# Attention with queries on partitions: value products against 65 columns, 72 rows in every score product, one transfer for the pooling tables

### What is the reference?

```python
proj = rmsnorm(x, norm_mix_pre) @ w_in                 # q | k | v | u, 512 columns each
q, k = rope(q), rope(k)
# each query attends to its own block of 256 keys (causal inside it) and to the 3 fully past
# blocks with the largest q . mean(k over block)
p = softmax(masked(q @ k.T) * 64 ** -0.5)              # per head
y_attn = p @ v
# trailing means over 2/4/8/16 tokens minus the token, per-group linear map, bias, scale
y_pool = (einsum('bsgi,gio->bsgo', mean_w(u) - u, w_pool) + b_pool) * pool_scale
mix = concat([y_attn, y_pool]) @ w_out
x = x + rmsnorm(mix, norm_mix_post)
# then a gated MLP with a depthwise causal conv of width 3, 2816 wide
x = x + rmsnorm(conv_ffn(rmsnorm(x, norm_ffn_pre)), norm_ffn_post)
```

### Which lines change?

`VA` holds for each tile and head 64 values and one column of ones (65 used columns of 66). The value product has 128 queries of `PT` as weights and these 65 columns as moving data, so a score tile of 512 queries takes four products; the result has queries on partitions, four blocks of 65 columns in one PSUM bank, and the denominator is the last column of a block. VectorE inverts 4 columns and multiplies; per pair of heads four 128x128 transposes on TensorE and one copy bring the result into `HY`. `PT` has 8 buffers instead of 4. All score products have 72 rows; rows 64 to 71 of groups 0 and 1 are zeroed by VectorE, and the block indicators are loaded after attention of group 1. Pooling matrices and `w_pool` come in one transfer, laid out on the host, issued after x tile 5 instead of 7. Two VectorE operations can also be placed on ScalarE.

```diff
-        VA = b16v(aVA, 6144).rearrange("p (t r n) -> p t r n", t=NT, r=4)
+        VA = b16v(aVA, 4224).rearrange("p (t h n) -> p t h n", t=NT, h=H)
+        yb = [b16v(aVA + 5184 + i * 256, 256).rearrange("p (q n) -> p q n", q=4) for i in range(2)]
...
+        def zero_rows(a, name, deps=()):
+            op("dve", lambda e: e.memset(MEM[64:72, a:a + 2048], 0.0), wr=[buf(name)], deps=deps, n=1650)
...
-                op("pe", lambda e, h=h, kt=kt, c0=c0, p=p, pb=pb: e.matmul(
-                    bk[pb.ids[0]][:, c0:512], lhsT=VA[:, kt, h // 2, 64 * (h % 2):64 * (h % 2) + 128], rhs=PT[p][:, c0:512],
-                    start=(kt == 0), stop=(kt == nkt - 1)),
-                   rd=[buf("PT%d" % p), VA_b[kt], buf("VAones%d" % (kt // 8))], n=512 - c0, **W(kt == 0, pb.b[0]))
+                for qb in range(c0 // 128, 4):
+                    op("pe", lambda e, h=h, kt=kt, qb=qb, p=p, pb=pb: e.matmul(
+                        bk[pb.ids[0]][:, qb * 65:qb * 65 + 65], lhsT=PT[p][:, qb * 128:qb * 128 + 128], rhs=VA[:, kt, h, 0:65],
+                        start=(kt == 0 and qb == 0), stop=(kt == nkt - 1)),
+                       rd=[buf("PT%d" % p), VA_b[kt], buf("VAones%d" % (kt // 8))], n=128, **W(kt == 0 and qb == 0, pb.b[0]))
...
-                    op("dve", lambda e, pb=pb, r=r, d0=d0: e.transpose(out=tden[r][d0:d0 + 64, :], in_=bk[pb.ids[0]][d0:d0 + 64, :]),
-                       rd=[pb.b[0]], wr=[tb])
...
+                    op("dve", lambda e, r=r, pv=pv: e.reciprocal(out=rec[:, r, :], in_=pv()[:, :, 64]),
+                       rd=[pb.b[0]], wr=[rcb], n=4, kind="x8")
+                    op("dve", lambda e, r=r, k=k, pv=pv: e.tensor_tensor(
+                        out=yb[k][:, :, 64 * r:64 * r + 64], in0=pv()[:, :, 0:64],
+                        in1=rec[:, r, :].unsqueeze(2).to_broadcast([128, 4, 64]), op=ALU.mult),
+                       rd=[pb.b[0], rcb], n=256, **W(r == 0, ybb))
+                    if r == 1:
+                        tu = Use(HI4)
+                        for qb in range(4):
+                            op("pe", lambda e, qb=qb, k=k, tu=tu: e.transpose(
+                                out=bkh[tu.ids[0]][:, qb * 128:qb * 128 + 128], in_=yb[k][:, qb, :], identity=ident),
+                               rd=[ybb, buf("cst")], n=128, slack=0.3, **W(qb == 0, tu.b[0]))
...
+                        sc.either(dict(act=lambda e, dst=dst, src=src: e.copy(out=dst, in_=src()),
+                                       dve=lambda e, dst=dst, src=src: e.tensor_copy(out=dst, in_=src())),
+                                  512, dict(dve="x2"), rd=tu.b, wp=[yT_b[G]])
...
-        dma("pool", "c2", [(poolA, poolA_d), (wpool, w_pool_d.rearrange("g i o -> i g o"))], wr=[buf("poolc")],
-            deps=[x7], nbytes=600000, cast=True)
+        dma("pool", "c2", [(b16v(aPL, 1024), poolc_d)], wr=[buf("poolc")], deps=[xsrc[5][1].w[-1]], nbytes=1048576, cast=True)
```

More of the change, by code:

```diff
@@ L352, in build @@
     w_down_d = din("w_down", [DFF, D])
-    w_pool_d = din("w_pool", [4, 128, 128])
     gains_d = din("gains", [3, 128, D])
@@ L361, in build @@
     blk_d = din("blkind", [8, S])
-    poolA_d = din("poolA", [128, 3, 4, 128])
+    poolc_d = din("poolc", [128, 2048])
     idtri_d = din("idtri", [128, 2, 128])
@@ L405, in build @@
         stg = [[b16v(aST + i * 512 + s * 256, 256) for s in range(2)] for i in range(3)]
-        tden = [f32v(aGP + i * 512, 512) for i in range(2)]
         g_fpost = f32v(aGP, 1024)
@@ L411, in build @@
         diffs = [b16v(aPL + 2304 + i * 256, 256) for i in range(2)]
-        PT = [b16v(aPT + i * 256, 256) for i in range(4)]
-        rinv = [f32v(aPT + 1024 + i * 512, 512) for i in range(2)]
+        PT = [b16v(aPT + i * 256, 256) for i in range(8)]
         wu = [b16v(a, 1024).rearrange("p (c n) -> p c n", c=8) for a in (aPL, aPL + 1024, aQT, aQT + 1024, aPT, aPT + 1024)]
@@ L422, in build @@
         mhalf = sm[:, 144:145]
+        pbs = sm[:, 148:152]
         aMK = carve(192)
@@ L428, in build @@
         kmD = b16v(carve(64), 64).rearrange("p (g s h j) -> p g s h j", g=2, s=2, h=4)
-        rec = f32v(carve(32), 32).rearrange("p (i j) -> p i j", i=2)
+        rec = f32v(carve(32), 32).rearrange("p (i j) -> p i j", i=8)
         gcol = f32v(carve(8), 8)
@@ L469, in build @@
         op("act", lambda e: e.activation(out=sm[:, 145:146], in_=mhalf, func=AF.Exp), rd=[buf("mhalf")], wr=[buf("tl")], n=1)
+        def zero_rows(a, name, deps=()):
+            op("dve", lambda e: e.memset(MEM[64:72, a:a + 2048], 0.0), wr=[buf(name)], deps=deps, n=1650)
+        zero_rows(aQT, "QTm0")
+        zero_rows(aKT, "KTind0")
         ones = float(np.array([0x3F803F80], np.uint32).view(np.float32)[0])
         def va_ones(half, deps=()):
-            op("dve", lambda e: e.memset(MEM[:, aVA + 3072 * half:aVA + 3072 * half + 3072].rearrange(
-                "p (a n) -> p a n", n=96)[:, :, 32:64], ones), wr=[buf("VAones%d" % half)], deps=deps, n=1024)
+            op("dve", lambda e: e.memset(MEM[:, aVA + 2112 * half:aVA + 2112 * half + 2112].rearrange(
+                "p (a n) -> p a n", n=33)[:, :, 32:33], ones), wr=[buf("VAones%d" % half)], deps=deps, n=64)
         va_ones(0)
@@ L490, in build @@
         for i in range(3):
-            xsrc[4 + i] = (f32v(aVA + 3072 + 1024 * i, 1024), buf("x%d" % (4 + i)))
+            xsrc[4 + i] = (f32v(aVA + 2112 + 1024 * i, 1024), buf("x%d" % (4 + i)))
         xsrc[7] = (f32v(aGP, 1024), buf("x7"))
@@ L558, in prep_norm @@
             rb = rsqrt(0, tt)
-            op("dve", lambda e: e.tensor_scalar(out=xn[xi], in0=xa, scalar1=rs[0][:, tt:tt + 1], scalar2=None, op0=ALU.mult),
-               rd=[xab, rb], wr=[xb], n=1024, kind="x2")
+            sc.either(dict(
+                dve=lambda e: e.tensor_scalar(out=xn[xi], in0=xa, scalar1=rs[0][:, tt:tt + 1], scalar2=None, op0=ALU.mult),
+                act=lambda e: e.activation(out=xn[xi], in_=xa, func=AF.Copy, scale=rs[0][:, tt:tt + 1])),
+                1024, dict(dve="x2", act="sb"), rd=[xab, rb], wr=[xb])
             return lambda: transposes(tt, xb, hT_b[tt], xi, 0.0 if tt < 4 else 0.8)
@@ L680, in vu1, with src @@
             if s == 0:
[L681 to L689, removed]
+                dst = VA[:, tt, :, 0:64]
+                def src():
+                    return bk[u.ids[0]].rearrange("p (h n) -> p h n", h=H)
+                sc.either(dict(act=lambda e: e.copy(out=dst, in_=src()), dve=lambda e: e.tensor_copy(out=dst, in_=src())),
+                          512, rd=u.b, wr=[VA_b[tt]])
             else:
@@ L694, in vu1 @@
                           512, rd=u.b, wr=[buf("ur%d" % (tt % 5))])
+        op("pool", lambda e: e.tensor_tensor(out=pbs, in0=colp[:, 0:4], in1=colp[:, 4:8], op=ALU.mult), rd=[buf("c1")],
+           wr=[buf("pbs")], kind="one")
         def pool_mix(G):
@@ L714, in pool_mix @@
                    rd=[buf("df%d" % (g % 2)), buf("poolc")], wr=[b[1].b[0]])
[L715 to L718, removed]
+                dst = HY[:, 4 + g, G * 512:(G + 1) * 512]
+                sc.either(dict(
+                    dve=lambda e, g=g, b=b, dst=dst: e.tensor_scalar(
+                        out=dst, in0=bk[b[1].ids[0]], scalar1=colp[:, g:g + 1], scalar2=colp[:, 4 + g:5 + g],
+                        op0=ALU.add, op1=ALU.mult),
+                    act=lambda e, g=g, b=b, dst=dst: e.activation(
+                        out=dst, in_=bk[b[1].ids[0]], func=AF.Identity, scale=colp[:, 4 + g:5 + g], bias=pbs[:, g:g + 1])),
+                    512, dict(act="ptr", dve="ptr"), rd=[b[1].b[0], buf("c1"), buf("pbs")], wp=[yT_b[G]])
         def attn(G):
             nkt = 4 * G + 4
-            nr = 64 if G < 2 else 72
             its = [(h, kt) for h in range(H) for kt in range(nkt)]
@@ L733, in qk @@
                 u = qu[n]
[L734 to L737, removed]
+                op("pe", lambda e: e.matmul(bk[u.ids[0]][:, c0:512], lhsT=KT[kt // 4][0:72, h, (kt % 4) * 128:(kt % 4) * 128 + 128],
+                                            rhs=QT[G % 2][0:72, h, c0:512], start=True, stop=(nd < 0)),
+                   rd=[buf("KT%d_%d" % (kt // 4, h // 4)), buf("QT%d_%d" % (G % 2, h // 4)),
+                       buf("QTm%d" % (G % 2)), buf("KTind%d" % (kt // 4))], wr=u.b, n=512 - c0)
                 if nd >= 0:
@@ L746, in attn @@
                 c0 = max(0, kt - 4 * G) * 128
-                u, pb, p = qu[n], pu[h], n % 4
+                u, pb, p = qu[n], pu[h], n % 8
                 op("act", lambda e, c0=c0, u=u, p=p: e.activation(out=PT[p][:, c0:512], in_=bk[u.ids[0]][:, c0:512], func=AF.Exp,
@@ L757, in attn @@
                 if kt == nkt - 1:
-                    r = h % 2
-                    v0, d0 = 64 * r, 64 * (1 - r)
-                    tb, rcb, rib = buf("tden%d" % r), buf("rec%d" % r), buf("rinv%d" % r)
-                    op("dve", lambda e, pb=pb, r=r, d0=d0: e.transpose(out=tden[r][d0:d0 + 64, :], in_=bk[pb.ids[0]][d0:d0 + 64, :]),
-                       rd=[pb.b[0]], wr=[tb])
```

(46 more changed lines are left out.)

### What does the profiler show before the change?

One profiled execution on the slowest core, in us unless ns is written; L12 is line 12 of the kernel. 1 busy time (PEld: TensorE's weight loads), 2 busy tenths in 40 slices (PEclk: granted clock), 3 DMA queues, 4 the chain that ended last, 5 costly groups with the idle time before them and its releaser, 6 DMA issues.

```text
span 856.3 us, 13525 instructions; the slowest of 8 cores (851.1 to 856.3 us)
## 1 busy us (share of the span) xinstructions
PE 808.5 (94%) x4148; PEld 374.2 (44%) x4148; DVE 530.6 (62%) x747; ACT 414.5 (48%) x664; POOL 280.8 (33%) x312
## 2 busy tenths in 40 slices
PE   3898799999999999989999999999999999999995
PEld 1463234344445444444444444444444444444442
DVE  4958856674754647475777877432277777773322
ACT  4275158527778889873455544211144445442111
POOL 1530321221312454534565455510034444331000
PEclk9999899999999999999999999999999999999999
DMA  8992021111176433445677766823344444101221
GB/s 257 317 243 79 32 56 59 53 38 53 39 119 127 142 126 124 149 124 99 126 160 140 141 117 119 135 81 142 124 100 75 82 80 79 30 1 50 98 87 61
DMA packets 31573, 91.24 MB, mean 107 GB/s; under 512 B 4496, under 2 KB 10384, under 8 KB 30480
## 3 DMA queue, kind: packets, MB, share of 16 engines
q0 software_dynamic: 13216, 32.77, 23.3%
q1 hardware_dynamic: 18288, 57.62, 19.9%
HBM read 100.99 MB, written 16.78 MB: 138 GB/s over the span
## 4 chain that ended last, share of the span: by engine, by line
PE 86%; DVE 5%; issue 3%; DMA 2%; ACT 2%; POOL 1%; DVEq 0%; POOLq 0%; SPq 0%; ACTq 0%
PE ps L837 35%; PE ps L920 18%; PE ps L734 7%; PE ps L751 7%; PE ps L584 6%; PE ps L788 6%; PE ps L675 5%; DMA MEM<-w_pool 2%; PE ps L566 1%; PE ps L739 1%; DVE MEM L516 1%; DMA MEM<-x 1%; DVE MEM L590 1%; DVE MEM L766 0%; DVE MEM L769 0%
## 5 line engine op out<-in xcount | busy, mean ns | idle before, releaser
L837 PE MATMUL ps<-MEM 128*128 128x512 bf16 x1408 | 307.2, 379 | 1.2 <-DVE MEM L857 1.2
L837 PEld LDWEIGHTS ps<-MEM 128*128 128x128 bf16 x1408 | 137.4, 98 | 167.0 <-issue 3.4
L748 ACT ACTIVATE MEM<-ps 128x512 bf16<-128x512 f32 (+1 forms) x320 | 160.6, 535 | 81.6 <-PE ps L734 45.3
L847 ACT ACTIVATE MEM<-ps,MEM 128x1024 f32<-128x1024 f32 x88 | 105.8, 1202 | 143.6 <-PE ps L837 134.8
L920 PE MATMUL ps<-MEM 128*128 128x512 bf16 x704 | 152.3, 379 | 0.0
L850 DVE SCALAR_TENSOR_TENSOR MEM<-ps,MEM 128x1023 f32<-128x1023 f32 x88 | 112.8, 1281 | 57.1 <-ACT MEM L847 56.8
L873 POOL TENSOR_TENSOR MEM<-MEM 128x1024 bf16<-128x1024 f32 x44 | 103.7, 2357 | 120.4 <-DVE MEM L860 80.6
L853 DVE SCALAR_TENSOR_TENSOR MEM<-ps,MEM 128x1022 f32<-128x1022 f32 x88 | 112.7, 1281 | 8.5 <-DVE MEM L850 0.5
L734 PE MATMUL ps<-MEM 72*128 72x512 bf16 (+3 forms) x320 | 110.1, 350 | 1.8 <-ACT MEM L748 1.5
L751 PE MATMUL ps<-MEM 128*128 128x512 bf16 (+1 forms) x320 | 107.5, 349 | 0.4 <-DVE MEM L769 0.4
L920 PEld LDWEIGHTS ps<-MEM 128*128 128x128 bf16 x704 | 68.8, 98 | 83.1
(11 more groups left out here) (84 smaller groups left out, 713.2 us busy)
## 6 DMA issues: line engine op xcount, KB each, us to landing
MEM<-w_up_r POOLq DMA_DIRECT2D x44, 512.0 KB, 5.9
MEM<-x SPq DMA_DIRECT2D x32, 512.0 KB, 4.6
x1s<-MEM SPq DMA_DIRECT2D x16, 512.0 KB, 3.2
MEM<-x1s SPq DMA_DIRECT2D x16, 512.0 KB, 3.7
out<-MEM SPq DMA_DIRECT2D x15, 512.0 KB, 2.6
MEM<-w_down POOLq DMA_DIRECT2D x22, 256.0 KB, 6.6
MEM<-w_qk SPq DMA_DIRECT2D x4, 1024.0 KB, 15.5
MEM<-w_vu SPq DMA_DIRECT2D x4, 1024.0 KB, 20.8
```

Source lines behind the costliest of these rows:

```text
L748: op("act", lambda e, c0=c0, u=u, p=p: e.activation(out=PT[p][:, c0:512], in_=bk[u.ids[0]][:, c0:512], func=AF.Exp, scale=SCALE), rd=u.b, ...
L837: mm = op("pe", lambda e, c=c, half=half, pr=pr, ws=ws, tb=tb: e.matmul(bk[pr.ids[tb]], lhsT=wu[ws][:, c, half * 128:(half + 1) * 128], rh ...
L847: op("act", lambda e, pr=pr, ch=ch, ts=ts: e.activation(out=tA[ts], in_=ps(pr)[:, :], func=AF.Identity, scale=cwb[:, ch, 2:3], bias=cwb[:, ...
```

### What were the times without the change?

| | |
|---|---|
| time, median of 3 runs | 857.36 us (856.42 to 857.49) |
| profiled execution: its time / its span | 857.87 us / 856.3 us (slowest core) |
| TensorE busy / VectorE / ScalarE / GpSimd | 808.5 / 530.6 / 414.5 / 280.8 us |
| chain that ended last, by engine | PE 86%, DVE 5%, issue 3%, DMA 2%, ACT 2% |
| chain, score products (L734) and value products (L751) | 7% and 7% |
| exponentials (L748) | 320, busy 160.6 us |
| mean granted TensorE clock, cores 0 to 7 | 0.992 to 0.994 |

### Did it help?

The edit saved 4.5% of the run time.

The changed kernel takes 818.4 us (818.08 and 818.65) against 857.4 us: ratio 0.9546, 95% interval 0.9523 to 0.9569, or 39 us less. The forecast was 849.5 us.

What follows compares the result with a forecast made beforehand. The prediction took TensorE to bound the kernel (86% of the chain of waits). Its terms, -5 (value products) + 3.6 (transposes) - 4 (VectorE holes) - 2.6 (pooling wait), gave -8 us: 849.5 us, range 839 to 860.

Steps and rivals of the forecast that it cites:

- 3.6 for the transposes: Attention, end of each head pair: the 64 transposes back on TensorE cost 0.056 us each, adding 3.6 us.
- The 72 rows cost no columns: Score products on TensorE: using 72 rows throughout adds no columns; no time was credited or charged.
- So the load sets the pace and fewer columns buy little: Value products on TensorE: weight loads set 0.050 us per piece, 54 us for 1,088, saving about 5 us.
- half the columns would suggest 27: Value products on TensorE: the saving in us that halving columns would suggest, set against the forecast's 5 us.
- The wait for the pooling weights: TensorE's 2.63 us wait for the pooling weights should go, credited as 2.6 us saved.
- VectorE's shorter ending: Head endings: serial VectorE work shrinks from over 2 us to about 1; 4 us credited at attention's ends and rope passes.
- The strongest way to the other side: Pieces cost 0.056 us, transposes add 3.6, new holes open, nothing is recovered: about 863 us; slower given 0.18.

### Why the direction was right and the size was wrong

The forecast was 8 us less, 849.5 us; measured were 39 us less, 818.4 us, far outside the stated 839 to 860. The main cause of the measured outcome is what the forecast dismissed in one sentence, the 72 rows in every score product, together with the single, earlier pooling transfer that lets their gain through: with the old value product and all the rest of the change the kernel took 836.0 us, 20.6 less than before at unchanged columns on TensorE, where the forecast had 2.6 for this half. In the changed kernel 64 rows put back alone cost 14.6 us and the two old transfers alone 12.6 us. The new value product, its ending and its buffers bring the other 17.6, where the forecast had 5.4 (5 less 3.6 for the transposes, and 4 for VectorE).

**"The 72 rows cost no columns."** True, and not the point. The score products of the first two groups had 64 rows and stood between products of 128 rows. In the trace of before a change between 64 and 128 rows costs 0.1 us (medians 99 and 105 ns beyond the columns, 186 changes, 19.6 us); between 72 and 128 rows it costs 2 to 6 ns. Putting 64 rows back into the changed kernel, in the same order of instructions, took it from 818.4 to 833.0 us. This was in the trace before the change: two 512-column products of unlike rows started 0.32 us apart, and like ones 0.22. I took the price of a 512-column product from a run of like products and never looked at the attention's own sequence. The Trainium skill, "TensorEngine Tiling (Array Packing)", Available Configurations, lists 64 rows as a row tiling of its own. The Trainium skill, "TensorEngine Tiling (Array Packing)", Key Properties, says that changing the tiling mode drains TensorE. The 0.1 us per change would fit that; no run here shows that it is such a drain.

**"So the load sets the pace and fewer columns buy little" (0.050 us per value product).** This term was mis-sized. I divided the busy time of 32 products of 32 columns (1.9 us) by their number, taking the start-up off two or three times; but they ran in seven stretches among other products (two of 13, one of 2, four alone), and each stretch adds a whole modelled length of 0.18 us. Thirteen of them in a row take 0.48 us in the same trace:

```profile
239.27 0.48 PE L633 MATMUL ps<-MEM 128*128 128x32 bf16 x13
```

(0.48 - 0.18) / 12 = 0.025 us each, weight loads included. The new value products with 65 columns came every 0.030 us, 33 us for all 1,088, where the forecast had 54 us. Against the 58 us of columns of the old ones that is 25 us less, and 28.5 us by columns alone, where I counted 5 us. (The forecast's "half the columns would suggest 27" should read 28.9 us at its own price: 70,720 columns remain of 139,264.) The Trainium skill, "TensorE: Matmul & The Clock Gate", Back-to-back issue gap, gives about 60 cycles, 25 ns, for 1 to 64 columns; the 0.025 us seen here agrees.

**What the columns became.** With 128 instead of 65 columns per value product the changed kernel took 828.9 us, only 10.5 us more for 28.5 us of columns. With the short products TensorE waits for the exponentials: the intervals before score products hold 17.5 us beyond the columns, against 3.4 us with the long ones, and 134 of the 139 longer ones end 144 or 145 ns after an exponential. So the value product is worth 10.5 us by its columns here, and waits for ScalarE take most of the rest.

**The wait for the pooling weights, credited with 2.6 us.** A wait was priced by its length in the old order. With the two old transfers the changed kernel took 831.0 us, 12.6 us more: the wait was 9.94 us long there, since TensorE reached it 2.3 us earlier than in the kernel before and the weights landed 4.9 us later, and TensorE then ran 5.9 us at half its clock. The two parts need each other: the kernel before with 72 rows alone (zeroed rows and later block indicators included) took 853.1 to 854.3 us, 3 us less than before, since the wait, 2.63 us at most in the profile before, grew to 7.1 to 11.6 us and the clock was low for longer (0.74 in the mean over 60 to 80 us). A TensorE hole of this length was followed or joined by time at 1.2 GHz in the kernel before (0.88 in the mean at 100 to 120 us, after a hole of 5 us) and in both these runs. Past its first 40 us the changed kernel has no hole over 1.1 us, and its granted clock is over 0.9 in every one of the 40 slices of the run.

**VectorE's shorter ending, credited with 4 us.** Right in kind, and less than half of it in size: with the multiply done five times, so that a head's ending needs about as much of VectorE's time as before (2.3 us), the changed kernel took 820.2 us, 1.8 us more.

**The strongest way to the other side** (863 us) rested on 0.056 us per value product, and on new holes. Neither came: it was 0.030 us, and the longest hole past the first 40 us was 1.1 us.

Undone one at a time in the changed kernel, 72 rows, pooling transfer, columns and VectorE's ending give 14.6, 12.6, 10.5 and 1.8 us back. That these add up to about the whole is not a law: alone in the old kernel the 72 rows gave 3 us. Not run by themselves were the single transfer in the old kernel, the two kinds of operation that may move to ScalarE, and the eight `PT` buffers; their own shares stay open. Whether the transfer's earlier issue or its shape did more was not separated either; on the slowest core of each profile it was issued 4.4 us earlier than `w_pool` and landed in 6.3 us less.

### What carries over to other kernels?

Read the price of a matmul from the start-to-start interval in the sequence in which it stands, not from a group's busy time: the busy time hid 0.1 us at each change between 64 and 128 rows and made the 32-column products look twice as dear as they are. Where a contraction of 64 sits among contractions of 128, try padding it past 64 with zero rows: here that was free in columns and saved 14.6 us. When an engine gets faster, re-price every wait on a transfer that it meets later: here the transfer came hardly sooner or even later, and most of the gain turned into a longer wait and low clock until the transfer was moved too.

### What did the runs show of the hardware that was not expected?

- A change between 64-row and 128-row products costs 98 to 106 ns on TensorE (medians of two kernels), in either direction; between 72 and 128 rows 2 to 6 ns.
- A product of 65 columns with its own 128x128 weight load is started every 0.030 us, one of 32 columns every 0.025 us, so these weight loads were hidden at that pace.
- One transfer of 512 KB landed 7.3 to 9.1 us after its issue over the 8 cores, while one of 128 KB with the group axis moved, issued behind another, took 6.1 to 13.6 us in the kernel before and 12.8 to 17.2 us in the changed kernel with the two old transfers. Which of its differences did it was not separated.
- With the two old transfers TensorE ran for 5.9 us at half its clock behind a wait of 9.94 us, in the kernel before for 5.7 us behind a hole of 5.0 us.
